# Modulation products in column groups, the first norm's modulation in column form, and half of the depthwise convolution as diagonal products on the matrix engine

## The chip, the cores and the metric

One core of a Trainium2 chip runs the whole kernel. The metric is the device time in microseconds. The kernel before took 2157.39 us, the median of 3 runs (2155.68 to 2158.07).

## The reference, cut to what matters

Two layers of a diffusion backbone over 256 latent tokens x and 256 context tokens xc, 1024 wide, all in 32-bit floats. In each layer:

```
mx = split(silu(c)     @ w_mod[l] + b_mod[l], 6)      # w_mod[l] is 1024 x 6144
mc = split(silu(c_ctx) @ w_mod[l] + b_mod[l], 6)
hx = rmsnorm(x,  g_mix[l]) * (1 + mx[1]) + mx[0]      # hc in the same way
px = split(hx @ w_in[l])                              # 2848 columns
...  gated linear attention (4 heads, 2 directions), neighbourhood attention
     (6 heads) and a convolution module, whose core is a depthwise convolution
     of 31 taps over 256 channels, then a layernorm and silu
x  = x + mx[2] * (concat(...) @ w_out[l])
h2 = rmsnorm(x, g_ffn[l]) * (1 + mx[4]) + mx[3]
x  = x + mx[5] * moe(h2)                              # 16 experts, 2 for each token
```

In the last layer only the latent tokens go on past the attention.

## The kernel before, in words

Tokens lie in 4 tiles of 128 (two latent, two context). Each engine has its own instruction list, written out by hand, and runs it strictly in order; semaphores tie the lists together. Products write into banks of PSUM that `take` hands out in turn from four, and `take` waits until the bank's fourth last user has been emptied.

**Start.** TensorE turns silu(c) and silu(c_ctx) into `scol` (128 x 2 for each of the 8 slices of the contraction). A unit of the modulation product (`mod_unit`, L1581 to 1588) is one block of 256 columns of `w_mod` (1 MB, one slot of a ring of three, `dring`): 8 products one after the other, each with 2 stationary columns and 256 moving ones, summed in one bank (L1587). VectorE adds the bias row (L1163), and after four units of a part that holds a scale multiplies by the gain (L1169). GpSimd writes the finished rows to memory (`modd`) and reads them back spread over all 128 partitions (`rows`). The first 8 units (parts 1 and 0 of layer 0) run before the first norm. SyncE loads no `w_in` before the last of these rows has landed (L535).

**First norm** (`norm`, `norm_act`). For each tile: ScalarE sums the squares (L438), VectorE multiplies by 1/rms and the scale row (L1073) and adds the shift row (L1077), TensorE transposes (L1601), ScalarE writes the high half (L451) and VectorE the low half (L1086) of the split that the next products read. The products with `w_in` follow as 29 jobs (`sub_job`, L1629 and L1635), which need each weight block split too (L861, L1187).

**Attention stage.** The neighbourhood attention is a list of steps (24 in layer 0, 12 in layer 1), one for a head and a tile. In step n TensorE does scores(n+1) (L1672, L1673), the transposes of the probabilities of n (L1687), the modulation units shared out over the steps (24 units in layer 0, 16 in layer 1, L1587) and the product with the values (L1694). ScalarE does the exponential of n+1 (L912). VectorE does the maximum of n+1 (L1271), one tap of the convolution, the copy of the transposed probabilities (L1280), the modulation results (L1163), the other taps of the step (L1298; 62 in each layer: 31 taps by two halves of 128 channels), and the output (L1287). The steps are woven into four groups of the gated linear attention. A group begins on VectorE with differences of the running sums (L1330, L1333), from which ScalarE computes nine exponentials (L925 to 935). Then comes the first step of the group on all engines. Only then VectorE forms the keys (L1336), TensorE transposes them (L1708), and the rest follows: products L1716, L1728, L1744, L1748, with further steps between. In layer 0 a group has 4 steps (1, 1 and 2), in layer 1 it has 2 (1, 0 and 1). The steps left over (8 and 4) run behind the groups, with five parts of the convolution's layernorm and the attention's output norm on VectorE (`tail`).

**Rest.** The output projection (L1793), the second norm, the router, and a loop over blocks of 64 expert rows (L1867, L1882), whose products use 32 stationary columns in four column groups of the array.

## Time and profile before

| what | value |
|---|---|
| median of the runs shown | 2157.39 us |
| the profiled execution's own time | 2156.54 us |
| its span, first to last instruction | 2154.7 us |
| TensorE busy | 1825.9 us (85%), mean granted clock 0.918 |
| VectorE busy | 543.7 us (25%) |
| ScalarE busy | 298.8 us (14%) |
| GpSimd busy | 178.8 us (8%) |
| read from and written to HBM | 255 GB/s over the span |

Busy shares are means over very different stages: what an edit is worth is read from the stage in which it lies. In rows of the chain of waits, an entry is a stretch of the chain of work that ended last: its start in us, its length in us, the engine and line. In the order of time the number behind the start is the length of the group, and brackets give the idle time before it and what ended it. A clock of 1.00 is 2.4 GHz and 0.50 is 1.2 GHz.

### The profile page before, as it was taken

What the parts mean: (1) busy time and instruction counts of PE and PEld (TensorE: products, weight loads), DVE (VectorE), ACT (ScalarE), POOL (GpSimd) and SP (SyncE); (2) the same over time, 40 slices, a digit from 0 to 9 for tenths busy, and PEclk for the clock granted to TensorE, in tenths of its full rate; (3) what the DMA queues carried; (4) which work ended last, traced back from release to release, by engine and by line L of the source; (5) the groups of instructions that cost most, each with busy time, mean ns of one, the idle gap of its engine ahead of it and who ended that gap; (6) DMA issues with size and microseconds to landing.
All of it is one profiled execution on the core that took longest, in us unless ns stands there. A gap on an engine that the chain in (4) does not pass through costs nothing.

```text
span 2154.7 us, 49704 instructions
## 1 busy us (share of the span) xinstructions
PE 1825.9 (85%) x21428; PEld 1107.7 (51%) x21440; DVE 543.7 (25%) x1053; ACT 298.8 (14%) x595; POOL 178.8 (8%) x306
## 2 busy tenths in 40 slices
PE   6699988997599998899876499889759998878993
PEld 2579544445366664466433388445436664434551
DVE  0444566444100000000000644665310000000002
ACT  0332221111000000000000342221100000000001
POOL 3300000000200000000002230000010000000000
PEclk9799988997799999999998699778879999999996
DMA  8642232482046999999995493234717999999995
GB/s 264 170 146 69 94 117 93 150 321 70 16 179 255 362 406 407 408 397 400 403 416 182 137 243 123 89 98 139 291 47 294 388 404 409 414 406 409 406 409 198
DMA packets 160036, 551.02 MB, mean 256 GB/s; under 512 B 18890, under 2 KB 95788, under 8 KB 110820
## 3 DMA queue, kind: packets, MB, share of 16 engines
q1 hardware_dynamic: 127956, 487.83, 58.4%
q0 software_dynamic: 17648, 49.70, 8.0%
q10 hardware_dynamic: 14368, 12.59, 2.0%
q8 instruction: 45, 0.74, 0.1%
q14 instruction: 19, 0.16, 0.0%
HBM read 520.98 MB, written 29.09 MB: 255 GB/s over the span
## 4 chain that ended last, share of the span: by engine, by line
PE 64%; DMA 21%; DVE 7%; issue 2%; ACT 2%; SPq 2%; POOL 1%; ACTq 0%; DVEq 0%; POOLq 0%
PE ps L1867 20%; PE ps L1882 10%; DMA arena<-in_w_down 9%; DMA arena<-in_w_gate 9%; PE ps L1587 7%; PE ps L1635 7%; PE ps L1629 4%; PE ps L1793 4%; PE ps L1673 2%; PE ps L1847 2%; PE ps L1728 1%; DMA dring<-in_w_mod 1%; DVE arena L1298 1%; PE ps L1687 1%; PE ps L1855 1%
## 5 line engine op out<-in xcount | busy, mean ns | idle before, releaser
L1867 PE MATMUL ps<-arena 128*32 128x256 f32 x11264 | 644.7, 384 | 67.3 <-DMA arena<-in_w_gate 40.5
L1867 PEld LDWEIGHTS ps<-arena 128*32 128x32 f32 x11264 | 357.7, 111 | 338.6 <-DMA arena<-in_w_gate 59.0
L1882 PE MATMUL ps<-arena 128*32 128x256 f32 x5632 | 331.5, 384 | 30.3 <-DMA arena<-in_w_down 24.3
L1882 PEld LDWEIGHTS ps<-arena 128*32 128x32 f32 x5632 | 179.3, 111 | 159.3 <-issue 42.0
L1552 DVE TENSOR_TENSOR arena<-arena,ps 128x256 f32<-128x256 f32 x88 | 33.1, 417 | 804.4 <-ACT arena L991 804.4
L1587 PE MATMUL ps<-dring,scol 128*2 128x256 f32 x768 | 196.8, 417 | 13.2 <-DMA dring<-in_w_mod 13.2
L1587 PEld LDWEIGHTS ps<-dring,scol 128*2 128x2 f32 x768 | 66.8, 91 | 132.4 <-issue 57.2
L991 ACT ACTIVATE arena<-ps 128x256 f32<-128x256 f32 x88 | 29.0, 381 | 562.7 <-PE ps L1867 562.7
L1546 DVE COPY arena<-ps 128x512 f32<-128x512 f32 x46 | 31.8, 691 | 280.8 <-PE ps L1847 280.8
L1635 PE MATMUL ps<-hT_hi,sub_hi 128*128 128x512 f32 (+2 forms) x240 | 92.9, 387 | 6.5 <-DVE sub_lo L1187 6.5
L1187 DVE TENSOR_TENSOR sub_lo<-dring,sub_hi 128x768 fp32r<-128x768 f32 (+2 forms) x54 | 55.8, 1037 | 150.2 <-ACT sub_hi L861 150.1
L1635 PE MATMUL ps<-hT_lo,sub_hi 128*128 128x512 f32 (+2 forms) x240 | 92.1, 384 | 0.0
L1635 PE MATMUL ps<-hT_hi,sub_lo 128*128 128x512 f32 (+2 forms) x240 | 92.0, 384 | 0.0
L1847 PE MATMUL ps<-const,dring 64*128 64x64 f32 x368 | 53.8, 288 | 43.7 <-DMA dring<-h2l,idx 43.7
L791 POOL COPY idx<-idx 64x1 int32 x44 | 7.8, 178 | 985.3 <-PE ps L1847 985.3
L1793 PE MATMUL ps<-dring,arena 128*128 128x512 f32 x192 | 83.0, 593 | 3.9 <-DMA dring<-in_w_out 2.8
L1601 PE MATMUL ps<-const,arena 128*128 128x128 f32 x112 | 25.5, 403 | 70.2 <-DVE arena L1077 43.5
L1003 ACT COPY arena<-ps 128x256 f32<-128x256 f32 x88 | 28.4, 375 | 370.1 <-PE ps L1882 370.1
L1847 PEld LDWEIGHTS ps<-const,dring 64*128 64x128 f32 x368 | 47.4, 211 | 62.1 <-DMA dring<-h2l,idx 43.9
L861 ACT CAST sub_hi<-dring 128x768 fp32r<-128x768 f32 (+2 forms) x54 | 48.2, 896 | 173.2 <-PE ps L1635 125.0
L1298 DVE SCALAR_TENSOR_TENSOR arena<-arena,ccol 128x512 f32<-128x512 f32 (+1 forms) x120 | 66.9, 603 | 0.2
L1793 PEld LDWEIGHTS ps<-dring,arena 128*128 128x128 f32 x192 | 36.2, 190 | 48.8 <-issue 48.8
(241 smaller groups left out, 1648.3 us busy)
## 6 DMA issues: line engine op xcount, KB each, us to landing
arena<-in_w_gate SPq DMA_DIRECT2D x128, 1024.0 KB, 14.4
arena<-in_w_up SPq DMA_DIRECT2D x128, 1024.0 KB, 16.6
arena<-in_w_down SPq DMA_DIRECT2D x128, 1024.0 KB, 22.0
dring<-in_w_mod SPq DMA_DIRECT2D x48, 1024.0 KB, 5.3
dring<-in_w_in SPq DMA_DIRECT2D x12, 1536.0 KB, 11.4
yd<-arena ACTq DMA_DIRECT2D x176, 64.0 KB, 7.8
rows<-modd POOLq DMA_DIRECT2D x20, 512.0 KB, 6.9
dring<-in_w_out SPq DMA_DIRECT2D x4, 1536.0 KB, 6.4
```

What stands on the lines that cost most here:

```text
L861: did(act.copy(hi, src), "sub_hi", l, n)
L1187: did(dve.tensor_tensor(lo, src, hi.bitcast(F32), ALU.subtract), "sub_lo", l, n)
L1298: did(dve.scalar_tensor_tensor(ca4[:, ct, 0:n, :], cp4[:, ct, 0:n, j:j + SEQ], ccol[:, ct, j:j + 1], ca4[:, ct, 0:n, :], ALU.mult, ALU.add ...
L1552: dve.tensor_tensor(hb3[:, j, :], hb3[:, j, :], psum[j][:, QW:2 * QW], ALU.mult).then_inc(s["mul"], 1)
L1587: mm = pe.matmul(b[0:2, 0:MW], scol[:, kk, :], w[:, kk * MW:(kk + 1) * MW], start=kk == 0, stop=kk == KD - 1)
L1629: mm = pe.matmul(psum[t][:, 0:UW], h[:, kk, t * P:(t + 1) * P], w[:, k2, :], start=(kk, j) == (0, 0), stop=(kk, j) == (KD - 1, 2))
L1635: mm = pe.matmul(b[0:wd, 0:width], w[:, kk, :], h[:, kk, 0:width], start=(kk, j) == (0, 0), stop=(kk, j) == (KD - 1, 2))
L1673: mm = pe.matmul(b[:, 0:T - k0], nq3[r, h // 2, t * P:(t + 1) * P], nk3[r, h // 2, k0:T], start=not lat, stop=True, skip_group_check=True)
L1793: mm = pe.matmul(b[:, :], hT3[:, kk, t * P:(t + 1) * P], slabs(("out", l, kk // 3))[:, (kk % 3) * D + c * 512:(kk % 3) * D + (c + 1) * 512 ...
L1847: mm = pe.transpose(psum[6][:, kk * U:(kk + 1) * U], xe[0:U, kk // 2 * 2 * P + kk % 2:(kk // 2 + 1) * 2 * P:2], ident[0:U, 0:U])
L1867: mm = pe.matmul(psum[j][32 * g:32 * g + 32, at:at + QW], xT3[:, kk, 32 * j:32 * j + 32], w[:, c * D + g * QW:c * D + (g + 1) * QW], start ...
L1882: mm = pe.matmul(psum[3 + j][32 * g:32 * g + 32, 0:QW], gT4[:, j, c, 32 * m:32 * m + 32], w[:, c * D + g * QW:c * D + (g + 1) * QW], start ...
```

## The change

A modulation unit (`mod_unit`) still has its 8 products of 256 moving columns, but with 32 stationary columns (`scol` is widened, the rest zero), and slice kk goes to column group kk % 4; one more product ahead of them adds the bias (48 rows deep, from all biases loaded once at the start, with 1 added where the part is a scale). ScalarE then copies the 128 x 256 partial sums to SBUF (`mod_partial`), and TensorE adds up the four groups by a product with a 0/1 matrix (`mod_sum`): for parts 0 and 1 in column form (two products with 128 stationary and 2 moving columns), for the others in row form (2 stationary, 256 moving columns). VectorE copies the result. Parts 0 and 1 thus stay on the chip as columns; the path through `modd` and `rows`, and the loads of bias and gain rows by GpSimd, remain only for parts 2 to 5 (with the gain of part 4).

The first norm multiplies by 1/rms only; the transposed tiles are copied out unmodulated, and then, in 16 pieces of 128 x 256, ScalarE applies scale and shift for the high half and VectorE applies them and subtracts for the low half. In layer 0 only two units run ahead of the norm's transposes; the six others follow them.

The 31 taps of channel half 0 move from VectorE to TensorE. ScalarE builds for each tap a 128 x 128 diagonal matrix (`diagonals`), TensorE multiplies it with the shifted inputs of each token tile and sums in spare columns of the attention's banks (`conv_tap`), and ScalarE copies the sums out at the end. Half 1 stays on VectorE.

```diff
...
         rows = sb("rows", [P, 4, D])
-        scol = sb("scol", [P, KD, 2])
+        scol = sb("scol", [P, KD, 32])
+        gcol = sb("gcol", [P, KD, 2])
+        mcol = sb("mcol", [P, DEPTH, 2, KD, 2])
...
+        NDG = 12
+        def diag(j):
+            return hT[:, NT * NWID + j % NDG * P:NT * NWID + (j % NDG + 1) * P]
+        def taps_at(l, n):
+            of = len(GROUPS) * sum(na_between(l))
+            return share(range(CK), n, of) if n < of else []
+        def conv_acc(t):
+            return psum[t][:, GWID:GWID + P]
...
                 sp.dma_start(nh[s:s + 1, 0:D], src).then_inc(*dma("crows", s))
+            sp.dma_start(nh[2:2 + DEPTH, D:2 * D], io["g_mix"]).then_inc(*dma("grows"))
+            sp.dma_start(brow, io["b_mod"].rearrange("l (n d) -> (l n) d", d=MW)).then_inc(*dma("brow"))
...
-                sp.wait_ge(*(past(f"comb{NT - 1}", l - 1) if l else past("rows_mix1", 0)))
+                if l:
+                    sp.wait_ge(*past(f"comb{NT - 1}", l - 1))
...
+            def mod_partial(ml, part, u):
+                if before := before_partial(ml, part, u):
+                    act.wait_ge(*past("w_full", "msum", *before))
+                did(act.copy(partial(ml, part, u), full("mod", ml, part, u)[:, 0:MW]), "w_act", "mod", ml, part, u)
+            for n, (ml, part, u) in enumerate(mod_seq()[0:2]):
+                mod_partial(ml, part, u)
...
+                if l == 0:
+                    for ml, part, u in mod_seq()[2:2 * MU]:
+                        mod_partial(ml, part, u)
+                for kk in range(KD):
+                    for s_ in range(NT // NX):
+                        if (kk, s_) == (0, 0):
+                            act.wait_ge(*past("mcol", l))
+                            for t in range(NT):
+                                for c in range(2):
+                                    act.wait_ge(*emptied("ht", l, "mix", t, c))
+                        sl = slice(s_ * SEQ, (s_ + 1) * SEQ)
+                        did(act.activation(hTh[:, kk, sl], xnT3[:, kk, sl], ACT.Identity, scale=mcol[:, l, 0, kk, s_:s_ + 1],
+                                           bias=mcol[:, l, 1, kk, s_:s_ + 1]), "ht_hi", l, kk, s_)
...
                         if n + 1 < len(lst):
                             na_exp(n + 1)
+                        diagonals(n + 2)
+                        for ml, (part, u) in share(mod_units(l), n, len(lst)):
+                            mod_partial(ml, part, u)
+                def diagonals(n):
+                    for j in taps_at(l, n):
...
+                            act.wait_ge(*past("tapped", l, j - NDG))
+                        did(act.activation(diag(j), ident, ACT.Identity, scale=ccol[:, 0, j:j + 1]), "diag", l, j)
+                act.wait_ge(*past("w_full", *sub_key(l, len(SUBS) - 1)))
+                act.wait_ge(*emptied("cc", l))
+                diagonals(0)
                 na_exp(0)
...
                     nt = len(tiles_out(l))
+                    if part == 0:
+                        act.wait_ge(*past("tapped", l, CK - 1))
+                        act.wait_ge(*past("group_done", l, *GROUPS[-1]))
+                        for t in tiles_out(l):
+                            did(act.activation(ca4[:, 0, t // NX, t % NX * P:(t % NX + 1) * P], conv_acc(t), ACT.Identity,
+                                               bias=ccol[:, 0, CK:CK + 1]), "cevac", l, t)
...
-                    did(dve.scalar_tensor_tensor(buf, xres[:, t, :], stat[:, 28 + t:29 + t], rows[:, scale, :], ALU.mult, ALU.mult))
+                    if which == "mix":
+                        did(dve.tensor_scalar(buf, xres[:, t, :], stat[:, 28 + t:29 + t], None, ALU.mult), "h1", l, t)
+                        return
+                    did(dve.scalar_tensor_tensor(buf, xres[:, t, :], stat[:, 28 + t:29 + t], rows[:, SCALE, :], ALU.mult, ALU.mult))
                     own()
-                    if t % NX == 0 and (l, which) == (0, "mix"):
-                        dve.wait_ge(*past(f"rows_mix{s}", 0))
-                    did(dve.tensor_tensor(buf, buf, rows[:, shift, :], ALU.add), "h2" if which == "ffn" else "h1", l, t)
+                    did(dve.tensor_tensor(buf, buf, rows[:, SHIFT, :], ALU.add), "h2", l, t)
...
                 def turned(t):
-                    if which == "mix":
-                        for c in range(2):
-                            dve.wait_ge(*past("ht_hi", l, t, c))
-                            at = (slice(None), slice(4 * c, 4 * c + 4), slice(t * P, (t + 1) * P))
-                            did(dve.tensor_tensor(hTl[at], full("ht", l, which, t, c)[:, :].rearrange("p (k n) -> p k n", k=4),
-                                                  hTh[at].bitcast(F32), ALU.subtract), "w_dve", "ht", l, which, t, c)
-                        return
-                    did(dve.tensor_copy(hT3[:, 0:4, t * P:(t + 1) * P],
+                    dst = xnT3 if which == "mix" else hT3
+                    did(dve.tensor_copy(dst[:, 0:4, t * P:(t + 1) * P],
                                         full("ht", l, which, t, 0)[:, :].rearrange("p (k n) -> p k n", k=4)),
...
+            did(dve.tensor_scalar(brow, brow, cst("plus1")[64:64 + DEPTH * 6 * MU, :], None, ALU.add), "brow1")
             def mod_out(ml, part, u):
+                b = full("msum", ml, part, u)
+                if as_columns(part):
+                    dst = mcol[:, ml, 1 - part, 2 * u:2 * u + 2, :]
+                    src = b[:, 0:4].rearrange("p (k s) -> p k s", s=2)
+                    if part == 1:
+                        g = gcol[:, 2 * u:2 * u + 2, ml:ml + 1].to_broadcast([P, 2, 2])
+                        did(dve.tensor_tensor(dst, src, g, ALU.mult), "w_dve", "msum", ml, part, u)
+                    else:
+                        did(dve.tensor_copy(dst, src), "w_dve", "msum", ml, part, u)
+                    if (part, u) == (mod_last_columns(ml), MU - 1):
...
                 row, gain, at, gain_at = mod_rows(ml, part)
-                if u == 0:
-                    dve.wait_ge(*past(f"mrow{at}", ml, part, "bias"))
+                if u == 0 and part in (4, 5):
+                    dve.wait_ge(*past("modd", ml, part - 2))
                 sl = slice(u * MW, (u + 1) * MW)
-                did(dve.tensor_tensor(row[:, sl], full("mod", ml, part, u)[0:2, 0:MW], row[:, sl], ALU.add),
-                    "w_dve", "mod", ml, part, u)
+                did(dve.tensor_copy(row[:, sl], b[0:2, 0:MW]), "w_dve", "msum", ml, part, u)
...
+                mod_out(ml, part, u)
             for l in range(DEPTH):
                 norm(l, "mix", range(NT), combine(l - 1))
+                if l == 0:
+                    for ml, part, u in mod_seq()[2:2 * MU]:
+                        mod_out(ml, part, u)
+                for kk in range(KD):
+                    for s_ in range(NT // NX):
+                        if (kk, s_) == (0, 0):
+                            for t in range(NT):
+                                for c in range(2):
+                                    dve.wait_ge(*emptied("ht", l, "mix", t, c))
+                        sl = slice(s_ * SEQ, (s_ + 1) * SEQ)
+                        dve.wait_ge(*past("ht_hi", l, kk, s_))
+                        did(dve.tensor_scalar(xnT3[:, kk, sl], xnT3[:, kk, sl], mcol[:, l, 0, kk, s_:s_ + 1],
+                                              mcol[:, l, 1, kk, s_:s_ + 1], ALU.mult, ALU.add))
+                        own()
+                        did(dve.tensor_tensor(hTl[:, kk, sl], xnT3[:, kk, sl], hTh[:, kk, sl].bitcast(F32), ALU.subtract),
+                            "ht_lo", l, kk, s_)
...
                 lst = na_list(l)
-                taps = [(j, ct) for j in range(CK) for ct in range(2)]
...
+                        dve.wait_ge(*past("cevac", l, tiles_out(l)[-1]))
...
+                r = 64 + (ml * 6 + part) * MU + u
+                pe.matmul(b[0:32, 0:MW], ident[64:64 + DEPTH * 6 * MU, r:r + 1].to_broadcast([DEPTH * 6 * MU, 32]), brow,
+                          start=True, stop=False)
                 for kk in range(KD):
-                    mm = pe.matmul(b[0:2, 0:MW], scol[:, kk, :], w[:, kk * MW:(kk + 1) * MW], start=kk == 0, stop=kk == KD - 1)
+                    g = kk % 4
+                    mm = pe.matmul(b[32 * g:32 * g + 32, 0:MW], scol[:, kk, :], w[:, kk * MW:(kk + 1) * MW],
+                                   start=kk in (1, 2, 3), stop=kk >= 4)
                 full(mm, "mod", ml, part, u)
-            for ml, part in MOD_EARLY:
-                for u in range(MU):
-                    mod_unit(ml, part, u)
+            def mod_sum(ml, part, u):
+                b = take(pe, "msum", ml, part, u)
+                pe.wait_ge(*emptied("mod", ml, part, u))
+                x = partial(ml, part, u)
+                if as_columns(part):
+                    for i in range(2):
+                        mm = pe.matmul(b[:, 2 * i:2 * i + 2], x[:, i * P:(i + 1) * P], cst("sum2"), start=True, stop=True)
+                else:
+                    mm = pe.matmul(b[0:2, 0:MW], cst("sum2"), x, start=True, stop=True)
+                full(mm, "msum", ml, part, u)
+            for ml, part, u in mod_seq()[0:2]:
+                mod_unit(ml, part, u)
+                mod_sum(ml, part, u)
...
                     turn_rows(l, "mix", t)
-                for t in range(NT):
-                    for c in range(2):
-                        pe.wait_ge(*emptied("ht", l, "mix", t, c))
+                if l == 0:
+                    for ml, part, u in mod_seq()[2:2 * MU]:
+                        mod_unit(ml, part, u)
+                        mod_sum(ml, part, u)
...
                         for kk in range(KD):
+                            if n == 0:
+                                for s_ in range(NT // NX):
+                                    pe.wait_ge(*past("ht_lo", l, kk, s_))
...
                             mod_unit(ml, part, u)
+                            mod_sum(ml, part, u)
+                        for j in taps_at(l, n):
+                            conv_tap(j)
...
+                def conv_tap(j):
+                    pe.wait_ge(*past("diag", l, j))
+                    for t in tiles_out(l):
+                        at = t % NX * P + j
+                        mm = pe.matmul(conv_acc(t), diag(j), cp4[:, 0, t // NX, at:at + P], start=j == 0, stop=False, skip_group_check=True)
+                    mm.then_inc(*up("tapped", l, j))
```

## Rows read from the trace of the kernel before

**Rows 1.** The page, part 4: the chain that ended last, shares by engine.
```profile
PE 64%; DMA 21%; DVE 7%; issue 2%; ACT 2%; SPq 2%; POOL 1%; ACTq 0%; DVEq 0%; POOLq 0%
```
**Rows 2.** Busy times in one stretch: length; PE, PEld, DVE, ACT, POOL; clock, DMA, GB/s.
```profile
268.00:316.00 48.00, 44.18 (x289) 23.16 (x290) 29.01 (x60) 7.21 (x18) 2.59 (x5) 0.82 0.36 115
```
**Rows 3.** The chain of waits, start of the kernel.
```profile
81.16 4.18 PE ps L1635 x9
```
**Rows 4.** The DMA issues: size of each, median us to landing.
```profile
dring<-in_w_mod SPq DMA_DIRECT2D x48, 1024.0 KB, 5.3
...
xres<-in_x SPq DMA_DIRECT2D x1, 1024.0 KB, 13.4
```
**Rows 5.** The order of time, start of the kernel.
```profile
6.76 3.43 SPq L526 DMA_DIRECT2D xres<-in_x  x1
...
54.45 1.06 ACT L438 ACTIVATE rt<-xres 128x1024 bf16<-128x1024 f32 x1 [47.53 <-DVEq L1039]
```
**Rows 6.** The chain of waits: the first and last group's differences in layer 0.
```profile
226.63 2.51 DVE arena L1330 x4
...
358.05 2.51 DVE arena L1330 x4
```
**Rows 7.** The order of time, second group of layer 0.
```profile
268.60 2.50 DVE L1330 TENSOR_TENSOR arena<-arena 128x512 f32<-128x512 f32 x4
268.76 3.62 PE L1587 MATMUL ps<-dring,scol 128*2 128x256 f32 x16
...
271.59 0.63 ACT L925 ACTIVATE arena<-arena 128x512 f32<-128x512 f32 x1 [8.52 <-DVE arena L1333]
...
275.73 0.19 ACT L912 ACTIVATION_READ_ACCUMULATOR arena<-ps,stat 128x1 f32 x1
...
276.04 0.67 DVE L1336 TENSOR_TENSOR arena<-arena 128x512 f32<-128x512 f32 x1
276.64 1.41 DVE L1343 TENSOR_TENSOR arena<-arena 128x256 f32<-128x256 f32 x4
...
276.77 0.66 PE L1708 MATMUL ps<-const,arena 128*128 128x128 f32 x4 [2.13 <-DVE arena L1336]
...
280.89 5.38 PE L1587 MATMUL ps<-dring,scol 128*2 128x256 f32 x16
...
309.31 3.62 PE L1587 MATMUL ps<-dring,scol 128*2 128x256 f32 x16
```
**Rows 8.** The chain of waits: products in column groups, and with 128 stationary columns.
```profile
256.90 1.81 PE ps L1744 x16
...
605.87 13.95 PE ps L1867 x256
...
626.10 1.86 PE ps L1882 x32
```
**Rows 9.** The page, part 5: ScalarE's copy of 128 x 256 from PSUM.
```profile
L1003 ACT COPY arena<-ps 128x256 f32<-128x256 f32 x88 | 28.4, 375 | 370.1 <-PE ps L1882 370.1
```
**Rows 10.** The order of time: VectorE's multiply-add with two scalar columns.
```profile
230.11 0.54 DVE L1294 TENSOR_SCALAR arena<-arena,ccol 128x512 f32<-128x512 f32 x1
```
**Rows 11.** The chain of waits: a step behind the groups, layer 0.
```profile
403.16 3.54 PE ps L1587 x16
...
408.29 3.54 PE ps L1587 x16
```
**Rows 12.** The chain of waits: the first norm of layer 1.
```profile
1208.16 1.24 DVE xres L1146
...
1223.29 2.90 PE ps L1635 x6
```
**Rows 13.** The order of time, layer 1: end of a group and start of the next.
```profile
1402.89 5.86 PE L1587 MATMUL ps<-dring,scol 128*2 128x256 f32 x16
...
1412.37 2.50 DVE L1330 TENSOR_TENSOR arena<-arena 128x512 f32<-128x512 f32 x4
...
1420.75 0.79 PE L1708 MATMUL ps<-const,arena 128*128 128x128 f32 x4 [2.61 <-DVE arena L1336]
```

165 lines of the change are left out of this document (78 added, 87 removed).

## The prediction

> **What bounds the kernel now.** I read the page's shares of the chain first [rows 1]: 64% of the span is TensorE. Most of that is the loop over the experts, which the change does not touch; its only business there is to be started earlier or later. So the change is decided in four places ahead of that loop: the start, the first norm of layer 1, the groups of the attention stage, and the steps behind the groups. For these I read the chain of waits, and then the order of time, stretch by stretch.
>
> At the start the first product with `w_in` runs at 81.16 [rows 3], because the first norm begins only when the eight units are nearly done: its sum of squares starts at 54.45, though ScalarE had been idle for 47.53 us [rows 5]. In the attention stage TensorE is busy 44.18 of 48 us, at a mean clock of 0.82 [rows 2]; the same unit of 16 records takes 3.62 us in one place of a group and 5.38 in another [rows 7]. One place of each group is different: its first step. From the start of the differences (268.60) to the transposes of the keys (276.77) VectorE leads: differences, maximum, tap, copy, bias, three taps, output, keys [rows 7]. TensorE did its unit meanwhile (268.76 to 272.38), and ScalarE its nine exponentials from 271.59, then the exponential of the next step, until 275.92 [rows 7]. That is 8.2 us in which the unit is free.
>
> **The start.** x is issued at 6.76 and lands 13.4 us later [rows 4, 5]; with two small transfers more ahead of it I take 20.7. From the first sum of squares to the first product with `w_in` were 26.7 us (81.16 − 54.45), some 23.5 of them to the end of the last transposes. Four additions of a row (1.2 us each), part of four multiplications and of the splits (about 2.5 together) and the wait for rows (0.7) go: 15.5, so the transposes end at 36. Six units are left then. The last three can be loaded only as the first three of them free their slots, at 5.3 us for a load [rows 4]; I take 3.3 us for each of the six, so 56. Then come 16 pieces in column form, VectorE leading: a multiply-add (half of the 0.54 of [rows 10], some 0.30), a subtraction (1.41/4 = 0.35, [rows 7]) and a wait of 0.03, 16 × 0.68 = 11. One split more, and the first product runs at 68: −13 us. The first w_in block is issued when the unit after the fifth is done and is there by then. Bounds: −21 if a unit takes 2.5 us and loads hide, 0 if these loads land as late as x did (13.4).
>
> **One unit of the modulation.** The nearest row is the expert product: 256 records in 13.95 us [rows 8], so 0.436 for 8 records, which are four products in four groups at once (two records make one product). A unit becomes the bias product (0.44), two rounds (0.87) and the end of the pipeline (0.2): 1.5 us at the full clock, 2.8 at half. Behind it ScalarE copies (0.375, [rows 9]; 0.45 to 0.5 with its waits), and the sum of groups takes 0.43 (four records of about 0.11, or two of 0.21), 0.86 at half clock. Together 2.45 us against 3.6 at the full clock, 4.1 against some 5.4 where the clock is mostly half.
>
> By the Trainium skill, *TensorEngine Tiling (Array Packing)*, section Key Properties, a change of tiling mode drains the array. A unit now has about three such changes. The four expert products behind a switch took 1.86 us [rows 8] against 1.74 by the rate above, so the row shows 0.13 for a switch; three for each of 40 units would add 16 us if none hid. By the rates alone it adds none.
>
> **Taps on TensorE.** 31 taps × 4 tiles in layer 0 and × 2 in layer 1, two records each. The nearest row is L1744, 128 stationary and 96 moving columns: 1.81/16 = 0.113 [rows 8]. A step of either layer has about 8 such products (two taps by four tiles, four by two): 16 records, 1.8 us at the full clock, 3.6 at half. The diagonals cost ScalarE about 0.2 each and lie aside, except below.
>
> **The first step of each group.** Here lies what I expect to decide. ScalarE's list has the copy of the partial sums behind the nine exponentials, the next step's exponential and the diagonals; TensorE's list has the sum, the taps and the product with the values behind that copy; VectorE's output and the keys wait for that product. From the start of the differences: ScalarE is done with the exponentials at 7.3 (275.92), diagonals 0.4, copy 0.35: 8.1. TensorE has idled some 6 us and runs at half clock, as behind shorter gaps before: sum 0.9, taps 3.6, values (8 records) 1.0: 13.6; output and keys 0.8: 14.4, against 8.2. That is +6.2 for each of eight groups. With the full clock it is +4, at most +7. Below +4 only if ScalarE were not in order.
>
> **The rest of a group.** Layer 0, three steps: each +0.65 at the full clock (2.45 + 1.8 − 3.6), +2.3 at half (4.1 + 3.6 − 5.4). Taking one of each and one between: +4. At the group's end VectorE no longer does its three late taps behind the unit (2.8 us there with bias and output); the product with the values and the output (1.1) stand in their place: −1.7. TensorE comes warm from the taps into the stretch behind the keys: −3. So −0.7. Against a group of 43.8 us (131.4/3, [rows 6]) that is +5.5 each, +22 for four. Bounds: all at full clock +5, all at half +38.
>
> Layer 1, one step behind the keys: 5.86 for the unit, then 3.6 of VectorE until the next differences (1408.75 to 1412.37, [rows 13]). After: 4.1 + 3.1, then 1.4; −0.9. A warmer clock gives −1. The first step again costs +6.2 (8.4 before, 1412.37 to 1420.75). +4.3 × 4 = +17, bounds −5 and +28.
>
> **Steps behind the groups.** They come every 5.13 us with all time on TensorE [rows 11]; no taps are left there. 14 units × 1.15 = 16, less 5, as the parts of the layernorm on VectorE come out from under TensorE: −11. Bounds −16 and 0.
>
> **Norm of layer 1.** From the last residual sum (ended 1209.40) to the first product 13.9 us [rows 12]. Ahead of it two tiles save their additions: −4. Behind it, two tiles save as much, but the 16 pieces (11 us) take the place of splits that ran beside the transposes: +4. I take 0, bounds −5 and +6. GpSimd's row loads go, on no chain that I see.
>
> **Sum.** −13 + 22 + 17 − 11 + 0 = +15 on the execution's own 2156.5 (span 2154.7 and 1.8 around it): 2171.5. The median of the runs is 0.9 above that execution, so **2172**.
>
> **Rivals.**
> 1. *The clock stays up.* The attention's TensorE list is denser in real work, its waits are 0.5 us, and in the first step of a group the clock is back before the taps. Then groups of layer 0 cost +10 in all, those of layer 1 +3, the steps behind give −13 and the start −17: 2156.5 − 17 = **2140**, faster. For it: units of 3.62 us follow within a group on ones of 5.38 [rows 7], so it recovers. Against it: it was low in every group of before, with gaps of 2 us (2.13 at 276.77), and now there is one of 6. Chance 0.27.
> 2. *The switches are paid and the clock is low in most of the stage.* Half of the 16 us for drains, groups of layer 0 +30 and of layer 1 +22, the rest as forecast with −6 behind the groups: −13 + 8 + 30 + 22 − 6 = +41, **2197**. It decides as soon as the mean clock of a group falls under 0.7. Chance 0.13.
> 3. *The start gives nothing.* Loads of the late units share the engines with the relative-bias transfers and the zero fill that now come earlier; if the last unit is done at 68 and not 56, the start gives −1 and the sum is **2184**. For it: x took 13.4 us [rows 4]. Against: most of that was a full queue at the very start. Chance 0.08.
>
> **How the numbers follow.** My forecast has 0.52. A measurement of this kernel tells apart about 0.2%, 4 us. Of the forecast 0.44 is slower and 0.08 within; rival 1 is 0.25 faster and 0.02 within; 2 and 3 are slower. So faster 0.25, same 0.10, slower 0.65. The forecast's own range is 2158 to 2185. The whole range takes in most of both sides: 2136 to 2194.
>
> **What would show it.** In the order of time of a group's first step, the sum of groups starts about 8 us behind the differences, waiting for ScalarE, and the keys' transposes come at 13 to 15. The first product with `w_in` runs near 68. Units take 1.3 to 1.7 us at the full clock, taps 0.113 us for a record. Steps behind the groups come every 4 us. The stage's mean clock is under 0.82. I am wrong if the wait in the first step is under 3 us, or if the start gives over 20.

## The result and the profile after

The changed kernel takes **2225.84 us** (median of 4 runs, 2224.30 to 2230.97) against 2157.43 for the kernel before beside it: ratio 1.032, 95% interval 1.0304 to 1.0335. The profiled execution spans 2222.5 us (before 2154.7), at a mean clock of 0.898 (before 0.918). The prediction said slower, 2172, and gave 2136 to 2194: the sign was right, the size was not, and the time lies 32 us above its range.

The spans divide at the same places of both traces. "Groups" runs from the first differences to the last product of the fourth group, "behind" from there to the first product of the projection.

| stretch, us | before | after | difference | predicted |
|---|---|---|---|---|
| to the first product with `w_in` | 81.2 | 78.7 | −2.4 | −13 |
| to the first differences, layer 0 | 145.5 | 145.7 | +0.2 | 0 |
| groups, layer 0 | 165.1 | 201.0 | +35.9 | +22 |
| behind, layer 0 | 60.9 | 66.5 | +5.6 | part of −11 |
| projection, experts, norm and `w_in` of layer 1 | 897.7 | 902.8 | +5.1 | 0 |
| groups, layer 1 | 122.4 | 149.9 | +27.5 | +17 |
| behind, layer 1 | 38.9 | 35.8 | −3.1 | part of −11 |
| rest | 643.1 | 642.1 | −1.0 | 0 |

The page, part 4, has nearly the chain it had [rows 1]:
```profile
PE 63%; DMA 21%; DVE 8%; ACT 4%; issue 2%; SPq 2%; POOL 1%; ACTq 0%; DVEq 0%; POOLq 0%
```
ScalarE's share went from 2% to 4%, and that small number is the change's signature: ScalarE now stands between two pieces of TensorE's work in every step. Busy times by stretch of the changed kernel (length; busy time and records of each engine; clock, DMA share, GB/s): the second group of layer 0, the counterpart of [rows 2]; then all groups and the steps behind them, layer 0 and layer 1.
```profile
281.42:332.07 50.65, 42.12 (x368) 27.98 (x367) 23.33 (x49) 10.79 (x30) 1.63 (x3) 0.90 0.34 105
...
224.40:425.40 201.00, 165.60 (x1374) 108.56 (x1374) 88.34 (x189) 41.05 (x117) 3.75 (x7) 0.80 0.27 85
425.40:491.90 66.50, 53.78 (x316) 30.67 (x314) 33.44 (x80) 18.32 (x44) 1.62 (x3) 0.72 0.54 175
1394.70:1544.60 149.90, 115.26 (x808) 68.66 (x809) 70.56 (x157) 34.94 (x97) 2.67 (x5) 0.72 0.23 74
1544.60:1580.40 35.80, 28.69 (x202) 15.08 (x201) 20.80 (x46) 12.70 (x25) 1.45 (x3) 0.95 0.61 206
```
In the groups of layer 0 TensorE idles 35.4 us (201.0 − 165.6); before it idled 15.7 (165.1 − 149.4). Idle time grew by 20, busy time by 16. Over the whole kernel, TensorE's idle time that the copy of the partial sums (L855) ended is 72.2 us.

The chain of waits of the changed kernel in the first step of the second group, the place that answers to [rows 7]:
```profile
281.42 2.51 DVE arena L1400 x4
...
283.95 0.44 DVE arena L1403
...
284.42 0.63 ACT arena L965
...
288.07 0.67 ACT arena L938 x2
288.73 0.58 ACT arena L955 x2
289.32 0.27 ACT arena L855
...
289.72 1.01 PE ps L1678 x2
290.73 3.71 PE ps L1801 x16
294.44 1.61 PE ps L1792 x8
...
296.37 0.60 DVE arena L1406
```
Read it downward: differences, nine exponentials from 284.42, the next step's exponential (L938), two diagonals (L955), and only then the copy of the partial sums (L855), which ends 8.2 us behind the start of the differences. The sum of groups (L1678) starts at 8.3, and all of it, the taps (L1801, 3.71 for 16 records) and the product with the values, runs at half clock. The keys (L1406) come at 15.0, the transposes at 15.6; before it was 8.2 [rows 7].

The order of time of the changed kernel on TensorE at the start, and two of the DMA issues of its first 90 us (count, size of each, median us to landing):
```profile
39.19 0.61 PE L1661 MATMUL ps<-crow,const 48*32 48x256 f32 x2
39.73 1.07 PE L1665 MATMUL ps<-dring,scol 128*32 128x256 f32 x16
41.44 0.58 PE L1676 MATMUL ps<-const,arena 128*128 128x2 f32 x4 [0.64 <-ACT arena L855]
...
52.02 1.03 PE L1661 MATMUL ps<-crow,const 48*32 48x256 f32 x2 [6.96 <-DMA dring<-in_w_mod]
52.98 1.94 PE L1665 MATMUL ps<-dring,scol 128*32 128x256 f32 x16
...
59.59 1.03 PE L1661 MATMUL ps<-crow,const 48*32 48x256 f32 x2 [3.05 <-DMA dring<-in_w_mod]
...
78.73 0.76 PE L1730 MATMUL ps<-hT_hi,sub_hi 128*128 128x512 f32 x1 [14.63 <-DVE sub_lo L1257]
```
```profile
dring<-in_w_mod SPq DMA_DIRECT2D x8, 1024.0 KB, 12.3
...
arena<-toep POOLq DMA_DIRECT2D x24, 64.0 KB, 7.0
```
The norm's transposes are over by 33.7 (predicted 36). Then the first units run every 2.76 us until loads run out: the last two wait 6.96 and 3.05 us for `w_mod`, whose eight loads here took 12.3 us (median), where the median of all 48 was 5.3 in the kernel before [rows 4]. A unit's first three rows also show the new round trip: a gap of 0.64 us between its products and its sum, for ScalarE's copy.

### The profile page after: what moved, and what is told of

It is laid out like the page before. It is cut to its first block, busy times and chain, and to the rows that moved or that the text cites. A ratio compares the mean times of both kernels' runs of the same rounds, so it can differ in the third digit from the quotient of the medians.

```text
span 2222.5 us, 51096 instructions
## 1 busy us (share of the span) xinstructions
PE 1835.1 (83%) x22036; PEld 1151.8 (52%) x22036; DVE 513.9 (23%) x1039; ACT 346.3 (16%) x735; POOL 159.7 (7%) x268
## 4 chain that ended last, share of the span: by engine, by line
PE 63%; DMA 21%; DVE 8%; ACT 4%; issue 2%; SPq 2%; POOL 1%; ACTq 0%; DVEq 0%; POOLq 0%
PE ps L1974 19%; DMA arena<-in_w_down 11%; PE ps L1989 10%; PE ps L1730 7%; DMA arena<-in_w_gate 6%; PE ps L1721 4%; PE ps L1900 4%; PE ps L1801 3%; PE ps L1665 2%; PE ps L1954 1%; PE ps L1792 1%; PE ps L1768 1%; PE ps L1835 1%; PE ps L1678 1%; PE ps L1661 1%
## 5 line engine op out<-in xcount | busy, mean ns | idle before, releaser
L1678 PE MATMUL ps<-arena,const 128*2 128x256 f32 x64 | 25.9, 497 | 62.0 <-ACT arena L855 59.0
L1801 PEld LDWEIGHTS ps<-arena 128*128 128x128 f32 x372 | 61.5, 258 | 16.6 <-issue 16.6
L1665 PE MATMUL ps<-dring,scol 128*32 128x256 f32 x768 | 67.6, 482 | 0.0
L1730 PEld LDWEIGHTS ps<-hT_hi,sub_hi 128*128 128x128 f32 (+1 forms) x240 | 45.1, 188 | 42.0 <-issue 31.6
L1801 PE MATMUL ps<-arena 128*128 128x128 f32 x372 | 66.7, 351 | 0.0
## 6 DMA issues: line engine op xcount, KB each, us to landing
arena<-in_w_gate SPq DMA_DIRECT2D x128, 1024.0 KB, 13.9
```

The lines of the kernel that those rows point to most:

```text
L1665: mm = pe.matmul(b[32 * g:32 * g + 32, 0:MW], scol[:, kk, :], w[:, kk * MW:(kk + 1) * MW], start=kk in (1, 2, 3), stop=kk >= 4)
L1678: mm = pe.matmul(b[0:2, 0:MW], cst("sum2"), x, start=True, stop=True)
L1730: mm = pe.matmul(b[0:wd, 0:width], w[:, kk, :], h[:, kk, 0:width], start=(kk, j) == (0, 0), stop=(kk, j) == (KD - 1, 2))
L1801: mm = pe.matmul(conv_acc(t), diag(j), cp4[:, 0, t // NX, at:at + P], start=j == 0, stop=False, skip_group_check=True)
```

## The experiments

### Summary of stretches

For each kernel, from the trace of its one profiled execution, "first steps" is the time from the differences to the keys' transposes, summed over four groups; "rest" is what else lies in the groups. Layer 0, then layer 1. Clock is the mean over the groups. How far such stretches move by themselves can be read from three kernels with the same attention stage, whose edits lie only ahead of it: sum_deferred, deferred_later and split_first (sections 2, 6 and 7) take 163.5, 157.3 and 160.3 us for the groups of layer 0 and 111.0, 115.4 and 119.5 for those of layer 1. The busy times of the first two, layer 0 and layer 1 of each, show that VectorE and ScalarE do the same and that TensorE's clock differs:
```profile
224.44:387.94 163.50, 153.84 (x1364) 100.14 (x1372) 88.32 (x188) 41.08 (x117) 3.71 (x7) 0.86 0.33 104
1346.55:1457.55 111.00, 97.37 (x802) 60.12 (x806) 70.22 (x156) 34.65 (x97) 2.68 (x5) 0.82 0.33 101
...
214.00:371.20 157.20, 149.57 (x1373) 98.29 (x1374) 88.30 (x188) 41.08 (x117) 3.69 (x7) 0.90 0.34 108
1332.50:1447.90 115.40, 104.44 (x807) 63.06 (x808) 70.47 (x156) 34.62 (x97) 2.67 (x5) 0.76 0.31 97
```
So a difference of some 6 us (layer 0) or 8 us (layer 1) between the groups of two kernels does not stand by itself.

| kernel | first steps | rest of groups | behind | clock |
|---|---|---|---|---|
| before | 30.8, 37.9 | 134.3, 84.5 | 60.9, 38.9 | 0.86, 0.75 |
| after | 57.5, 62.3 | 143.5, 87.6 | 66.5, 35.8 | 0.80, 0.72 |
| copy_first | 38.5, 50.3 | 146.5, 88.9 | 69.9, 35.9 | 0.83, 0.71 |
| sum_deferred | 30.5, 34.0 | 133.0, 77.0 | 59.3, 36.4 | 0.86, 0.82 |
| deferred_bank | 35.2, 42.1 | 134.0, 81.5 | 58.5, 34.4 | 0.84, 0.75 |
| rows_direct | 35.4, 43.1 | 151.3, 92.6 | 73.1, 43.8 | 0.90, 0.80 |
| taps_back | 47.1, 55.1 | 146.9, 85.0 | 73.0, 36.8 | 0.67, 0.60 |
| deferred_dve_taps | 32.3, 34.7 | 143.1, 80.0 | 54.5, 37.0 | 0.66, 0.68 |
| both_taps | 32.3, 34.9 | 131.5, 86.9 | 58.9, 35.9 | 0.88, 0.73 |
| before_taps_pe | 33.2, 40.2 | 137.3, 87.7 | 63.0, 38.4 | 0.94, 0.80 |

The theory under test: the work that the change puts on TensorE costs about what it saves, and the loss is in waits, above all the sum of groups behind ScalarE's copy. The rival: the work itself (units with their bias product and sum, and 16 products of taps a step) is the loss.

### 1. The copy ahead of the exponentials (copy_first)

```diff
                 for n_g, (d, f) in enumerate(GROUPS):
+                    for ml, (part, u) in share(mod_units(l), na_steps(l, n_g, 0)[0], len(lst))[:1]:
+                        mod_partial(ml, part, u)
                     act.wait_ge(*past("diffs", l, d, f))
...
-                    na(na_steps(l, n_g, 0))
+                    na(na_steps(l, n_g, 0), ahead=1)
```


> The changed kernel, in which ScalarE copies the partial sums of the first unit of each group's first step ahead of the nine exponentials instead of behind them. Nothing else moves. Theory A (the copy queued behind the exponentials is the largest loss: the keys are transposed 15.6 us behind the start of the differences instead of 8.2): the sum of groups starts near 3 us, the keys come at 9 to 10, eight groups gain 5 to 6 us each, 2226 becomes 2180 to 2186. Theory B (the loss is the work that TensorE was given, taps and sums at half clock, and the wait only shows where that work stands): at most 1 or 2 us for each group, 2210 to 2218. A detail within A: a step now takes five PSUM banks in turn out of four, so its product with the values takes the bank of the next step's scores and must wait for the next exponential, which still stands behind the nine; this would hold the keys at no less than 9 us.

Measured: 2198.89 us (2194.31 to 2201.70), ratio 1.0188 [1.0163, 1.0212]: 27 us under the changed kernel, between the two expectations. The first steps fell by 19.0 and 12.0 us, 31 in all, of which other stretches gave 4 back, and they did not fall to what they were before. TensorE in the first step of the second group, in the order of time:
```profile
281.64 0.59 PE L1680 MATMUL ps<-arena,const 128*2 128x256 f32 x2 [0.64 <-ACT arena L855]
282.16 2.05 PE L1803 MATMUL ps<-arena 128*128 128x128 f32 x16
285.76 1.10 PE L1794 MATMUL ps<-arena 128*128 128x64 f32 x8 [1.55 <-ACT arena L938]
287.84 0.65 PE L1817 MATMUL ps<-const,arena 128*128 128x128 f32 x4 [0.98 <-DVE arena L1408]
```
The sum starts 3.9 us behind the differences (277.75) and the taps run at full clock, 2.05. But the product with the values (L1794) waits 1.55 us, for ScalarE's exponential of the next step (L938). It has no use for that exponential; it wants its PSUM bank. A step now takes five banks (scores of n+1, transposed probabilities, unit, sum, values of n) where four go in turn, so the values of n take the bank of the scores of n+1, and these are free only when ScalarE has read them, behind the nine exponentials. In the changed kernel this second wait is hidden behind the first. TensorE's idle time that the copy ended fell from 72.2 us to 34.2.

### 2. Each sum one step later (sum_deferred)

```diff
                     for n in steps:
+                        if n:
+                            for ml, (part, u) in share(mod_units(l), n - 1, len(lst)):
+                                mod_sum(ml, part, u)
                         if n + 1 < len(lst):
                             scores(n + 1)
...
                             mod_unit(ml, part, u)
-                            mod_sum(ml, part, u)
```
(The result on VectorE moves likewise to the start of the next step.)

> The changed kernel with the sum over the column groups, and VectorE's copy of it, put one step later in the attention stage (at the head of the next step), so that TensorE never waits for ScalarE's copy, and the product with the values takes a bank that is not the next scores'. The work is the same. Theory A (waits): the 0.52 us between unit and sum goes in all 40 units (about 20 us) and the wait in the first step of eight groups goes (some 45 us): 2158 to 2170, keys at 8.5 to 10 us behind the differences. Theory B (work and clock): the waits turn into other waits, 2200 to 2215.

Measured: **2139.99 us** (2137.06 to 2142.87), ratio 0.9923 [0.9901, 0.9946]: 86 us under the changed kernel and 0.8% faster than the kernel before, though every product of the change is still there. The expectation was too high even on the theory of waits. It names the bank but puts no price on it: it said 45 us for the first steps and 20 for the other steps, and the first steps gained 55, the rest of the groups and the steps behind them 28. The chain of waits in the first step of the second group:
```profile
272.96 0.59 PE ps L1789 x4
273.55 0.55 PE ps L1665 x2
274.10 1.00 PE ps L1669 x16
275.10 1.98 PE ps L1810 x16
277.08 0.85 PE ps L1798 x8
...
278.24 0.61 DVE arena L1410
...
278.90 0.66 PE ps L1824 x4
```
The unit (L1665, L1669), taps (L1810) and values (L1798) follow without a gap; the keys' transposes (L1824) come 7.7 us behind the differences (271.19). Deferral also moves the sum's bank: ahead of the scores, so the values of n take the bank of a sum and not of scores. One edit takes away both waits and the 0.64 us of every other step.

### 3. Deferral with the bank wait put back (deferred_bank)

The sum of n−1 stands behind the unit of n instead of ahead of the scores: the copy still has a step's time, but the values again take the bank of the next scores. VectorE's result moves behind the output.
```diff
                             mod_unit(ml, part, u)
-                            mod_sum(ml, part, u)
+                        if n:
+                            for ml, (part, u) in share(mod_units(l), n - 1, len(lst)):
+                                mod_sum(ml, part, u)
```


> As the kernel with deferred sums, but the sum of the unit before stands behind the unit of this step instead of ahead of the next scores, and its result on VectorE behind the output: so the copy of the partial sums has a step's time as there, and the product with the values again takes the PSUM bank of the scores of the next step and waits for ScalarE's exponential. It sets the price of the bank wait alone. Theory A (the bank wait is a loss of its own, hidden in the changed kernel behind the wait for the copy): in each first step of a group the product with the values starts behind the exponential of the next step, 3 to 5 us later than with deferred sums, for seven or eight groups: 2158 to 2178. Theory B (only the wait for the copy costs): 2138 to 2145.

Measured: 2156.22 us (2149.20 to 2167.10), ratio 0.9996 [0.9977, 1.0014]: 16 us over the deferred kernel, 2 us under the first expectation and 11 over the second. The chain in the first step of the second group (differences at 269.55):
```profile
276.20 0.67 ACT arena L938 x2
...
276.91 1.12 PE ps L1798 x8
...
279.00 0.66 PE ps L1824 x4
```
The values (L1798) follow on the exponential of the next step (L938). The keys' transposes come at 9.4 us instead of 7.7. That is 1.7 us, not the 3 to 5 expected; first steps cost 4.7 and 8.1 us more in the two layers, the rest of the groups of layer 1 another 4.5. The edit changes the place of two instructions beside the bank, so the 16 us are those of this order, of which the rows show the bank wait as the releaser.

### 4. Late row units in one column group (rows_direct)

The later row units (parts 2 to 5) keep the bias product but sum up all eight products in one column group: no copy, no sum, four banks a step.
```diff
-                    g = kk % 4
+                    g = kk % 4 if as_columns(part) else 0
```


> The changed kernel with the 32 late units of parts 2 to 5 done in one column group: 9 products one after another into one place, no partial copy, no sum, VectorE copies the row out as before the change. Units of parts 0 and 1 stay as changed. Theory A: the wait of the first step goes in all eight groups (40 to 45 us), a unit costs 4.0 us in place of 2.7 at full clock (+1.3 in 32 units, but in a first step it lies beside VectorE): 2195 to 2205. Theory B: the column groups are worth more than their waits, 2225 or slower.

Measured: 2209.02 us (2206.34 to 2214.99), ratio 1.0235 [1.0214, 1.0255], 4 us over the first expectation. In the order of time a unit at full clock reads
```profile
370.79 0.61 PE L1663 MATMUL ps<-crow,const 48*32 48x256 f32 x2
371.33 3.64 PE L1667 MATMUL ps<-dring,scol 128*32 128x256 f32 x16
374.90 2.05 PE L1805 MATMUL ps<-arena 128*128 128x128 f32 x16
```
that is 3.6 us for eight products in one column group against 1.0 in four. The first steps are about 5 us over before in each layer (35.4, 43.1), no wait for ScalarE's exponentials being left in them, but the rest of the groups is the longest of all kernels, though the clock of layer 0 is the highest but one: TensorE is busy 180 of 187 us there. The deferred kernel (2140) is 69 us faster than this one, but not all of that is the column groups. The eight units that make layer 1's columns (parts 0 and 1) run in the steps behind the groups of layer 0, and there this kernel still has the copy, the sum and the wait of each (73.1 us against 59.3). In the groups of both layers, where each of its units stands in one column group, it takes 48 us longer than the deferred kernel (186.7 + 135.7 against 163.5 + 111.0). So column groups are worth their copy once the sum is deferred.

### 5. Where the taps belong (taps_back, deferred_dve_taps, both_taps, before_taps_pe)

In two kernels, the changed one and the deferred one, all 62 taps go back to VectorE.
```diff
-                taps = [(j, 1) for j in range(CK)]
+                taps = [(j, ct) for j in range(CK) for ct in range(2)]
...
-                        for j in taps_at(l, n):
-                            conv_tap(j)
```


> The changed kernel with the convolution's taps of channel half 0 back on VectorE (62 taps in each layer there), no diagonals and no taps on TensorE; modulation and first norm stay changed. Theory A: the wait for ScalarE's copy stays (5.5 us in each group's first step), only the taps behind it go; the keys come at 11 to 12 us, a gain of 4 in each first step, and 2 to 3 in the other steps less what VectorE's taps cost again: 2165 to 2185. Theory B (taps on TensorE are most of the loss of 68 us): 2155 to 2165, as before the change or better.

Measured: 2234.47 us (2212.70 to 2241.49), ratio 1.0368 [1.033, 1.0405], its profiled execution 2212.70, the fastest of them and 22 us under the median, so its row of the table flatters it. Both expectations missed widely: with 31 taps fewer on TensorE the kernel is no faster. The wait for the copy stayed (the sum starts 7.7 us behind the differences), and the clock fell from 0.80 and 0.72 to 0.67 and 0.60.

> The kernel with deferred sums and all 62 taps on VectorE again, as before the change. TensorE has 16 products (1.98 us at the full clock) less in each of 28 steps. Theory A (TensorE bounds these steps, so what it is spared is gained): 28 times 1.5 to 2 us, less what VectorE's own list then takes in the first steps (3 taps, 2.1 us, 8 times): 2100 to 2125. Theory B (VectorE becomes the bound and the clock falls, as in the changed kernel with the taps back, where it was 0.67 and 0.60 in the stages of both layers against 0.80 and 0.72): 2135 to 2160.

Measured: 2154.88 us (2142.76 to 2164.62), ratio 0.9995 [0.9975, 1.0015], 15 us over the deferred kernel: within the second expectation. So with the waits gone the taps on TensorE are a gain. That could be VectorE's shorter list or TensorE's clock. The next kernel separates them: the deferred kernel with TensorE's taps left in place and unused, while VectorE makes all 62.
```diff
-                taps = [(j, 1) for j in range(CK)]
+                taps = [(j, ct) for j in range(CK) for ct in range(2)]
...
-                        for t in tiles_out(l):
-                            did(act.activation(ca4[:, 0, t // NX, t % NX * P:(t % NX + 1) * P], conv_acc(t), ACT.Identity,
-                                               bias=ccol[:, 0, CK:CK + 1]), "cevac", l, t)
```


> The kernel with deferred sums (2140.0), TensorE's list unchanged with its 31 taps, but VectorE makes all 62 taps as well and its results are the ones used; the sums of TensorE's taps are dropped. It holds TensorE's work and gives VectorE back its own, so against the kernel with deferred sums and all taps on VectorE alone (2154.9) only TensorE's products are added. Theory A (that one lost by VectorE's longer list, 107.1 us busy in the groups of layer 0 against 88.3): at least as slow as it, 2153 to 2175. Theory B (it lost by the clock, 0.66 in those groups against 0.86, for want of TensorE work): back toward the deferred kernel, 2138 to 2148, with the clock at 0.83 or more in the groups of layer 0.

Measured: 2150.98 us (2144.25 to 2164.09), ratio 0.9977 [0.9954, 0.9999]. By the total neither expectation, and the total does not tell it from the kernel with all taps on VectorE alone (2154.88, runs from 2142.76 to 2164.62): what follows rests on one trace of each. Busy times of the groups, first all taps on VectorE alone, then taps on both:
```profile
223.00:398.40 175.40, 158.34 (x1140) 91.46 (x1140) 107.14 (x217) 32.69 (x87) 3.69 (x7) 0.66 0.30 95
...
1355.50:1470.20 114.70, 97.98 (x681) 54.68 (x682) 80.89 (x187) 26.14 (x68) 2.66 (x5) 0.68 0.30 97
```
```profile
222.90:387.00 164.10, 152.58 (x1365) 99.08 (x1374) 107.32 (x217) 41.18 (x117) 3.69 (x7) 0.88 0.33 104
1345.00:1467.00 122.00, 107.76 (x803) 65.40 (x808) 81.05 (x187) 34.71 (x97) 2.67 (x5) 0.73 0.28 92
```
VectorE does the same in both (107.14 and 107.32); ScalarE builds the diagonals again (41.18 against 32.69). In layer 0, 225 more records on TensorE (248 by the program) whose result nobody reads go with groups that are 11.3 us *shorter*: the clock rises from 0.66 to 0.88, and TensorE's busy time falls from 158.34 to 152.58. That is more than the 6 us by which the same groups differ from trace to trace, but the steps behind them give 4.4 back (54.5 and 58.9). The deferred kernel takes 163.5 in these groups, with the shorter list of VectorE; so by these traces the gain of the taps on TensorE goes in layer 0 with the clock and not with VectorE's list. In layer 1 the clock rises only from 0.68 to 0.73 and the groups are 7.3 us longer. That lies within the spread of the same groups there, and so it is not shown what the added records cost in layer 1; the deferred kernel's 111.0 against 122.0 is little more than that spread, and that VectorE's shorter list makes it is not shown.

The fourth kernel is the one before with this part of the change alone (diagonals, `conv_tap`, the copy at the end, taps of half 1 on VectorE).

> The kernel before with the convolution's part alone: 31 taps as diagonal products on TensorE, the units of the modulation and the first norm as before. Theory A (a tap on TensorE costs its products, 1.98 us a step at the full clock, where TensorE bounds the step, as in the kernel whose row units stay in one column group, 186.7 us for the groups of layer 0 against 165.1 before): 16 steps of the groups of layer 0 cost 20 to 25 us, those of layer 1 10 to 15: 2185 to 2200. Theory B (the added products lift the clock by as much as they cost, and VectorE's shorter list gives the rest): 2150 to 2165.

Measured: 2168.85 us (2160.75 to 2179.93), ratio 1.0052 [1.003, 1.0074], between the two. The groups cost 5.4 and 5.5 us more than before, not 20 to 25 and 10 to 15: the clock rose from 0.86 to 0.94 and from 0.75 to 0.80. How much of the added products the clock paid for and how much VectorE's shorter list, this kernel does not separate. Alone the taps are a small loss; in the deferred kernel, where a unit takes TensorE 2.2 us at full clock and not 3.6, they are a gain of 15.

### 6. The start (transfers_later, deferred_later)

```diff
                 pool.wait_ge(*past("tb", l))
+                if l == 0:
+                    pool.wait_ge(*past("mcol", 0))
                 pool.dma_start(bass.AP(toep
```


> The changed kernel with one wait more: the write of the padded bias table and the bias transfers behind it start only when the modulation columns of the first norm are written. Theory A (these transfers, not the modulation loads' own rate, hold the last modulation units back: units at 52.02 and 59.59 wait 6.96 and 3.05 us for a load): the last unit ends some 8 to 10 us sooner, the first product with w_in starts at 67 to 71 instead of 78.73, and the time is 8 to 12 us under the changed kernel, 2214 to 2218. Theory B (the loads run at their own rate whatever stands beside them): the first product stays within 2 us of 78.73 and the time within 3 us of 2225.8. A rival of its own: the transfers fall now into the stage of w_in and hold its weights back, which would show as a longer stage there (over 146 us) and the gain given back.

Measured: 2219.99 us (2216.58 to 2225.32), ratio 1.0292 [1.0267, 1.0317]: 6 us gained, less than the 8 to 12 expected, and not much more than the intervals of the two ratios leave open. The first product with `w_in` comes 3.6 us sooner, at 75.11. The eight loads of `w_mod` land in 7.7 us instead of 12.3 and no late unit waits for one. The units then set the pace themselves, at half clock, as the order of time shows:
```profile
49.94 1.06 PE L1663 MATMUL ps<-crow,const 48*32 48x256 f32 x2
50.93 1.93 PE L1667 MATMUL ps<-dring,scol 128*32 128x256 f32 x16
53.50 0.99 PE L1678 MATMUL ps<-const,arena 128*128 128x2 f32 x4 [0.64 <-ACT arena L857]
54.42 1.06 PE L1663 MATMUL ps<-crow,const 48*32 48x256 f32 x2
...
75.11 0.77 PE L1732 MATMUL ps<-hT_hi,sub_hi 128*128 128x512 f32 x1 [16.14 <-DVE sub_lo L1259]
```
The last four units start 4.48 us apart where the prediction had 3.3, then 16.1 us without work for TensorE where it had 12.

The same edit in the deferred kernel:

> The kernel with the deferred sums (each unit's sum of groups and result come one step later, 2140.0) and the later bias transfers together. Theory A (two separate losses, which add): 2140 less what the start gives, 8 to 12: 2128 to 2132, faster than the kernel before by 1.2 to 1.4%. Theory B (the start gives nothing or gives it back later): 2137 to 2143.

Measured: **2129.16 us** (2124.74 to 2131.80), ratio 0.9869 [0.9846, 0.9892], as expected: 10.8 us under the deferred kernel. Alone the same edit gave 6, so the sum of the two expectations came out in part by luck. The start is the same program in both kernels, but here the first four of the six late units start 2.76 us apart, at full clock, and the first product with `w_in` comes at 68.92 and not at 75.11.

### 7. The first job beside the pieces (split_first)

On top of deferred_later, ScalarE and VectorE split the first weight block of `w_in` between the first pieces of the norm, and the start's later units also defer their sums.
```diff
                 for kk in range(KD):
+                    if kk == 2:
+                        sub_low(0)
                     for s_ in range(NT // NX):
...
-                sub_low(0)
                 sub_low(1)
```


> The kernel with deferred sums and later bias transfers (2129.2), with two edits outside the attention stage: the six later units of the start also take their sums one unit later, and the first weight block of w_in is split after the first and second of the eight column pieces of the norm instead of behind all of them, so that TensorE's first job runs beside the remaining pieces, in both layers. If the first product waits only for this order: the first job of w_in (24 products, about 10 us) lies beside 10 us of VectorE's pieces, which gives 6 to 9 us in each layer, and the sums give 2 to 3 at the start: 2107 to 2118. Rival (TensorE then waits for each piece at a low clock and the next jobs wait for the second split, so that most is given back): 2122 to 2130.

Measured: **2121.56 us** (2119.60 to 2125.20), ratio 0.9833 [0.9796, 0.9871], 1.7% faster than the kernel before and the fastest of all; against deferred_later it is 7.6 us, with runs that overlap by half a microsecond. TensorE at the start, in the order of time:
```profile
61.88 0.76 PE L1741 MATMUL ps<-hT_hi,sub_hi 128*128 128x512 f32 x1 [8.71 <-DVE sub_lo L1246]
...
69.77 0.47 PE L1741 MATMUL ps<-hT_hi,sub_hi 128*128 128x512 f32 x1 [0.63 <-DVE hT_lo L1261]
```
The first product starts 7.0 us earlier than in deferred_later and the job's products then follow VectorE's pieces, waiting 0.3 to 0.8 us for each of four of them. At the first differences of layer 0 4.1 us of it are left, from the projection to those of layer 1 8.0 are gained, and the groups take 3 and 4 us longer than in deferred_later, which is no more than they differ from trace to trace: the total, 2121.56, lies between the expectation (to 2118) and the rival (from 2122).

## Why the prediction was right in its sign and wrong in its size

The step that was expected to decide, the wait for ScalarE's copy in a group's first step, cost what was said. What failed are the credits beside it: the shorter unit, the warmer TensorE in the rest of a group, the faster steps behind the groups and the earlier start were worth −34 us in the forecast and came as +17.5.

**The first step of each group: right in size.** It was put at 14.4 us against 8.2, +6.2 a group, +49.6 for eight. Measured: 15.6 in the group for which it was worked out, and 57.5 + 62.3 − 30.8 − 37.9 = +51.1 for all. The two diagonals took ScalarE 0.58 us (0.4 said, from no row), the copy was ready at 8.2 us (8.1 said), the taps took 3.71 (3.6), the values 1.61 (1.0 said), and the clock was at half, as said. The rival with the clock back before the taps did not happen. Of rival 2 (switches paid, low clock; 2197) the groups' cost came, +35.9 and +27.5 for its +30 and +22, but not its sign: the mean clock of the groups was 0.80 and 0.72, not under 0.7. What this step missed was a wait of its own kind: five PSUM banks a step out of four. In the changed kernel it costs nothing, since the other wait is longer; but it is the wait that the trace shows where moving the copy alone brought 27 us and not 51.

**The unit: mis-sized.** Predicted 2.45 us at full clock and 4.1 at half. Measured 0.55 + 1.04 + 0.64 + 0.59 = 2.82 and 0.98 + 1.91 + 0.64 + 1.01 = 4.54. The bias product, the two rounds and the sum each took more than the rate of 0.436 for eight records [rows 8] gives, together 2.18 against 1.74. The difference, 0.44, is about three times the 0.13 that the rows of before showed for a switch. By the Trainium skill, *TensorEngine Tiling (Array Packing)*, section Key Properties, a change of tiling mode drains the array; the unit has about three such changes. At 0.13 each they would make most of the 0.44, so the trace does not speak against it, but no run here takes the switches apart from the records' own times. Over 40 late units 0.37 a unit is 15 us, the size of the term that rival 2 carried by half and the forecast not at all.

**The rest of the groups: wrong sign.** Predicted −2.8 in layer 0 and −7.6 in layer 1, from late taps that VectorE no longer has and a warmer TensorE. Measured +9.2 and +3.1. The steps that failed are "TensorE comes warm from the taps: −3" and the unit's size. TensorE was no warmer: the mean clock of these stretches was 0.82 and 0.65, against 0.83 and 0.65 before, and its idle time in them was 9.4 and 8.7 us, against 2.0 and 5.3. With deferred sums the stretches are −1.3 and −7.5 against before, −8.8 in all for the −10.4 predicted (deferred_later: −10.7, split_first: −4.2). So most of the credit can be had without the round trip of 0.64 us in each step, which the changed kernel pays; the split between the layers changes from trace to trace.

**The steps behind the groups: −11 said, +2.5 measured** (+5.6 − 3.1). "14 units × 1.15" took each step at full clock. In the changed kernel the units of layer 0 start 4.3 and 4.7 us apart, then 7.7 (with 3.5 of the layernorm's products), 5.9, 7.2 and 7.2, and the last stretches go at a low clock:
```profile
433.00:471.00 38.00, 33.38 (x198) 16.84 (x200) 16.59 (x43) 11.37 (x30) 1.11 (x2) 0.76 0.64 208
471.00:492.00 21.00, 13.46 (x73) 9.78 (x65) 13.37 (x31) 5.92 (x11) 0.00 (x0) 0.53 0.39 129
```
Over all these steps the clock was 0.72 where it had been 0.94 before, and in the last stretch 0.53, nearly all of it at 1.2 GHz, with TensorE busy 13.46 of 21 us. That shorter units between waits that stay let it fall is argued and not shown. Even the deferred kernel has 0.74 in this place and gains 1.6 us in layer 0, and 2.5 in layer 1, of the 11 expected.

**The start: −13 said, −2.4 measured.** Rival 3's mechanism (chance 0.08) is what happened: the last unit waited for loads that shared the DMA engines with the table write, the bias transfers and the zero fill. It had been set aside because x, which took 13.4 us, was issued into a full queue; here the median load took 12.3. The last unit was done at 64.1, where the forecast had 56 and the rival 68. With these transfers held back the first product came 3.6 us sooner, a third of the miss of 10.6; the rest is units of 4.48 us instead of 3.3, at half clock, and pieces of 0.78 instead of 0.68, the first of them slower. In deferred_later, with the same start and four units at full clock, it came at 68.92, beside the 68 of the forecast.

**Layer 1's norm: 0 said, +1.4 measured**, but as a difference of two larger numbers than those given: from the experts' last product to the last residual sum it saved 6.5 us and not 4, and the part behind that sum (13.9 before [rows 12]) took 21.8, +7.9 and not +4. Of the other 3.7 us in that stretch of the table 1.1 lie in the stage of `w_in` and the rest in the projection and experts of layer 0; no run was made for them.

**The sum.** The costs were right, +49.6 for +51.1. The credits were −13, −10.4, −11 and 0, in all −34, and came as −2.4, +12.3, +2.5 and +5.1, in all +17.5. That is 52 us, nearly all of the error, and each miss has the same sign, which is why they did not average out. The bounds given for the single stretches hold all of them but the steps behind the groups: their slow ends add up to +72 (0, +38, +28, 0, +6), 2229. The stated range stopped at 2194, as if slow ends did not come together; what most of them had in common was a step longer by its round trip and a lower clock.

**What settles the cause.** The work of the change is not the loss: with the same products in another order it is 0.8% faster than before. The loss against that is 86 us: the wait for the copy behind the exponentials in eight first steps, the wait for the bank there, the round trip of 0.64 us in every other step, and the clock that goes with each. Copy first removes 27 of them; an order with the bank wait left in removes 70; deferral removes all. What remains open is how much of the second share is clock and how much is round trip, since no run has the one without the other.

## What to carry to other kernels

When an engine's result goes through a second engine and back, put the consumer one step later rather than behind the producer: the copy then has a whole step, whatever else is in the second engine's queue, and so has the PSUM bank. Count the banks a step takes against those that go in turn, for one more than fits makes a product wait for a reader that it has nothing to do with. And size credits as carefully as costs: time saved on TensorE is gained only if nothing else waits there and the clock stays up.

## What the runs showed of the hardware that was not expected

- Work that nobody uses can go with a shorter stage. In layer 0's groups, with 225 added records of 128 x 128, the granted clock was 0.88 and not 0.66, and the stage took 164.1 us and not 175.4 (one trace each). In layer 1, with 122 added records, the clock was 0.73 and not 0.68 and the stage took 122.0 us and not 114.7, within its spread: it is no rule, only a reason to read the clock of a stage before taking work from TensorE.
- The same instructions of all engines took 111.0, 115.4 and 119.5 us in layer 1's groups, at a clock of 0.82, 0.76 and 0.74, in three kernels that differ only ahead of the stage. A difference of that size between two traces needs the medians beside it.
- Eight products of 32 stationary and 256 moving columns take 3.57 us in one column group and 1.04 in four, at full clock. A sum over groups costs 0.59 more, and the copy between 0.64 unless it is given a step's time.
- Transfers on another queue held back the loads: 24 of 64 KB, one write of 1344 KB and the start of the zero fill beside the loads of `w_mod` took these from 7.7 us to 12.3 (with deferred sums from 7.4 to 11.6).
